# Modulation rows and a gate moved ahead into attention and S5, and one modulation row in another form

## The chip, the cores and the metric

The kernel runs on the 8 cores of one Trainium2 chip, each core on its own 64 of the 512 latent tokens. It is one launch in float32. The metric is the device time of the slowest core, in microseconds (us). A matrix product is a number of matmul instructions on TensorE (PE). VectorE is DVE, ScalarE is ACT, GpSimd is POOL, and SyncE (SP) issues most of the DMAs.

## The reference, cut to what matters

One layer of a backbone: three branches (attention, S5, Hyena convolution) read one input projection, sigmoid gates weigh them, and adaLN modulation comes from a conditioning vector `c`.

```python
mx = silu(c) @ ada_w + ada_b          # six rows of D = 1024: v = 0..3 of the kernel are rows 2..5
h  = modulate(rmsnorm(x, norm_mix), mx[0], mx[1])
z  = h @ w_in                         # columns: q, kv, rotary key, S5, Hyena, 3 gates
a_x = blocked_attend(q_x, k, v)       # 8 heads, 512 + 256 keys
s_x = s5_glu(s5_mixer(z_s5), w_glu)   # diagonal complex state space, both directions
e_x = hyena_mixer(z_hy, filters)      # order 2, FFT convolutions
merged = sum(sigmoid(gate_j) * (branch_j @ w_branch_j) for j in 0, 1, 2)
x = x + mx[2] * (merged @ w_out)
x = x + mx[5] * swiglu(modulate(rmsnorm(x, norm_ffn), mx[3], mx[4]))
return rmsnorm(x, final_norm)
```

The kernel computes `mx[0]` and `mx[1]` at its start; `mx[2]` to `mx[5]`, which it calls v = 0 to 3, are needed only after the branches have been merged.

## The kernel before

Each core computes keys, values, the S5 input and the Hyena input for all tokens, and queries, gates, merge and feed-forward for its own 64. The five engines run programs written out by hand, in a fixed order, that meet at semaphores; `phase_end(k)` is a barrier of TensorE, ScalarE and VectorE. The stages are: normalisation and input projection, Hyena input (phase 1), attention (phase 2), S5 (phase 3), the four half-width convolutions `CONVS` (phase 4), then merge, output projection and feed-forward.

**Weights.** All plain weights come in chunks of up to 1 MB, in the order of the list `plain`, through a ring of five slots of 8 KB per partition (chunk c in slot c modulo 5). SP issues a chunk's load once TensorE has closed the use of the chunk that had the slot. From the last of `w_branch_hy` on, sixteen more slots (`late_slots`, L335) join, each from the event named there on. Each SP wait holds all loads behind it.

**Products.** `own_product` (L556) multiplies the core's 64 tokens with a 1024-wide weight and uses both column halves of the array (`folded`, L553). `gate(j, b)` is such a product, with the output in PSUM bank b. `ada(v, b)` is one with `silx` (silu(c), copied to 64 columns). `ada_rows(v, b)` (L575) does the same sum in 32-column form with `silc`, into one 128x256 block; ScalarE copies that to SBUF (`arow`), and `ada_spread` (L588) spreads it to all tokens with two matmuls against `pick`. VectorE adds `ada_b` in `ada_out`.

**Attention.** It works in pairs p = 0 to 3: `keys(p)`, `scores(p)`, maximum and normalisation on VectorE, exponentials on ScalarE, transposes L883 and product with the values L895. ScalarE and VectorE evict `keys(p)` in turns (`keys_even`, `keys_odd`). ScalarE copies the rotary part of the keys (`krs`) into all four `kT` tiles after `keys_even(1)`. `second_gate` (L868) is a projection in pairs 2 and 3.

**S5.** For quarters q = 0 to 3 TensorE transposes the input matrices (`chunk_weights`, L933), forms chunk sums (`chunks`, L954) and inputs (`tokens_in`, L965). GpSimd makes the input matrices (`input_matrices(q)`, L2243), VectorE sums them up (`block_sums(q)`, L1973). Then VectorE runs the recurrence for quarters 2 and 3 and GpSimd that for quarters 0 and 1, each in `own_states`; TensorE waits for both before the output product L998:

```python
            pe.wait_ge(s["steps"], 1)
            pe.wait_ge(s["psteps"], 1)
            open_(1, "Y")
```

GpSimd starts its recurrence once `block_sums(1)` is done. `input_matrices(3)` wrote to the tiles of `input_matrices(0)`, so it stood in S5, behind their transposes.

**Convolutions.** For each `it`, TensorE makes signal spectra beside the taps of the next filter (`taps`), then `ada_rows`, then the next filter's spectra (`filter_spectrum`, L909), which wait for GpSimd's butterflies L2375 to L2380; `ada_spread` stands in their middle.

Of the kernel before, what the change touches and what calls it, by code (L numbers as in the profile page):

```python
# [21 lines left out]
ACT = mybir.ActivationFunctionType  # L22
# [4 lines left out]
P = 128  # L27
HP = P // 2
# [61 lines left out]
def build(nc, a, out):  # L90
# [3 lines left out]
    with ctx:  # L94
# [41 lines left out]
        silx = r("silx", [P, KD, HP])  # L136
# [95 lines left out]
        r = Region(R_U + 24 * K, END)  # L232
# [8 lines left out]
        lamw = r("lamw", [P, 14, NST])  # L241
        lam = {e: (lamw[:, 2 * i], lamw[:, 2 * i + 1]) for i, e in enumerate((1, 8, 64, 128, 256, 16, 32))}
# [25 lines left out]
        pms = ((pmr, pmi), (pmr1, pmi1), (pmr2, pmi2), (pmr, pmi))  # L268
# [60 lines left out]
        r = Region(END - 2 * K, END)  # L329
        arow = r("arow", [P, T // 2])  # L330
# [20 lines left out]
        ld = {n: sem("in_" + n) for n in ("small", "part0", "part1", "part2", "part3", "bias", "hyp", "sel", "uch", "s5", "s5b", "s5out", "krope", "ukv", "w3_0", "w3_1", "own",  # L351
# [75 lines left out]
        add(wrows(a["mla_w_uq"], 0, 2, 0, HEADS * QK), 2, HEADS * QK)  # L427
        add_pairs(a["w_in"], KD, O_GATE + 2 * D)
        for k in range(0, KD, 4):
            add(wrows(a["w_in"], k, 4, O_G2, W5), 4, W5)  # L430
        add_pairs(a["w_in"], KD, O_GATE + D)
        add_pairs(a[branch_w[0]], 4, 0)
        add_pairs(a["ada_w"], KD, 3 * D)
        add(wrows(a["s5_w_glu"], 0, 4, 0, W5), 4, W5)
        begin["window"] = {}
        for it in range(len(CONVS)):
# [4 lines left out]
            if it:  # L441
                add_pairs(a["ada_w"], KD, (0, 2, 4, 5)[it] * D)
# [58 lines left out]
        def _(pe):  # L501
# [69 lines left out]
            def ada(v, b):  # L571
                own_product(b, ("ada", v), lambda k: silx[:, k, :], KD)


# [13 lines left out]
            def ada_spread(v, b, count):  # L588
                pe.wait_ge(s["row"], count)
                open_(b, ("ada", v))  # L590
                for i in range(2):
                    ins = pe.matmul(bank(b, T // 2, i * (T // 2)), pick[:, i, :], arow[:, :], start=True, stop=True)
# [31 lines left out]
            pe.wait_ge(s["silu"], 2)  # L624
# [231 lines left out]
            keys(0)  # L856
            keys(1)
# [18 lines left out]
            for p in range(NPAIR):  # L876
                if p >= 2:
                    second_gate(p - 2)
# [47 lines left out]
            def chunk_weights(q):  # L926
                pe.wait_ge(s["pm"], (2, 3, 1, 4)[q])
                for part in range(2):
                    for d in range(2):
                        b = 2 + d  # L930
                        open_(b, ("WT", q, part, d))
                        for j in range(4):
                            ins = pe.transpose(bank(b, P, j * P), pms[q][part][:, 4 * d + j, :], ident)  # L933
# [128 lines left out]
            for it, (half_, o) in enumerate(CONVS):  # L1062
# [8 lines left out]
                if it < 3:  # L1071
                    ada_rows((0, 2, 3)[it], 5)
                if it + 1 < len(CONVS):
                    for j in range(4):
                        filter_spectrum(it + 1, j)
                        if j == 1:
                            if it == 0:
                                pe.wait_ge(ld["own"], 32)
# [1485 lines left out]
```

## Time and profile before

| | us |
|---|---|
| median of 3 runs | 582.23 (581.54 to 584.5) |
| the profiled execution | 579.56 |
| its longest span (core 3) | 577.8 |
| its other spans | 572.6 to 576.7 |
| TensorE busy | 468.8 (81% of the span) |
| VectorE, ScalarE, GpSimd busy | 280.7, 161.8, 166.0 |
| DMA | 111.99 MB, mean 194 GB/s |

The page gives each engine's busy share in 40 slices. TensorE is above 70% in nearly all of them; DMA is near full in the last twelve but one and has gaps in the middle. The chain that ended last is 49% TensorE, 23% VectorE, 12% DMA. A stage is read from TensorE's order of time: the idle time ahead of a group stands in brackets behind it, with what ended it. Where several semaphores end a wait, the row may say "issue". The filters and gates of a stage have fixed places in each engine's program, so a wait of one of them holds all that stands behind.

### The profile page before, as it was taken

To read this page: it belongs to the slowest core of one execution; us is meant where nothing else is said; L and a number is where in the kernel's file an instruction comes from. 1 tells how busy PE (TensorE), PEld (TensorE's weight loads), DVE (VectorE), ACT (ScalarE), POOL (GpSimd) and SP (SyncE) were. 2 spreads that over 40 slices of the span, in tenths; PEclk is the share of its full clock that TensorE was granted. 3 is DMA by queue.
4 is the path that set the end of the run, shared out by engine and by line. 5 is a ranking of instruction groups with operands and counts; after the bars stand their busy time and mean duration, and the time that the engine had idled before them with its cause. 6 is when DMAs were issued, how large, how long until landed. Compare 5 with 4: busy or idle time off the path is not lost.

```text
span 577.8 us, 7693 instructions; the slowest of 8 cores (572.6 to 577.8 us)
## 1 busy us (share of the span) xinstructions
PE 468.8 (81%) x2689; PEld 294.7 (51%) x2689; DVE 280.7 (49%) x592; ACT 161.8 (28%) x252; POOL 166.0 (29%) x241
## 2 busy tenths in 40 slices
PE   0378889977999875977878867889989996599994
PEld 0236667865687522444765425458768672233331
DVE  3458684176345534242788891177282683300102
ACT  3433633251432444422745202012011010210110
POOL 0000007882000008821827881651330600000000
PEclk9989999997999788889889996789989997989998
DMA  8993649641932031355052994266999299999992
GB/s 226 331 334 131 196 146 197 89 94 30 272 81 79 6 118 36 97 195 165 2 126 95 304 319 152 81 211 198 313 335 335 84 304 274 350 335 327 322 384 78
DMA packets 39298, 111.99 MB, mean 194 GB/s; under 512 B 2457, under 2 KB 13465, under 8 KB 35932
## 3 DMA queue, kind: packets, MB, share of 16 engines
q1 hardware_dynamic: 35168, 102.64, 55.2%
q10 hardware_dynamic: 4092, 8.86, 6.5%
q8 instruction: 21, 0.34, 0.2%
q14 instruction: 17, 0.14, 0.1%
HBM read 109.66 MB, written 0.26 MB: 190 GB/s over the span
## 4 chain that ended last, share of the span: by engine, by line
PE 49%; DVE 23%; DMA 12%; issue 5%; ACT 4%; POOLq 2%; POOL 2%; ACTq 1%; DVEq 1%; SPq 0%
PE PS L553 13%; PE PS L909 6%; DMA plain<-in_ada_w 4%; PE PS L546 3%; DMA plain<-in_ffn_w_down 3%; PE PS L547 3%; PE PS L548 3%; DMA xc<-in_xc 3%; DVE sz L1650 2%; DVE PS L1650 2%; DVE wlo L1653 1%; PE PS L954 1%; PE PS L852 1%; PE PS L868 1%; PE PS L789 1%
## 5 line engine op out<-in xcount | busy, mean ns | idle before, releaser
L553 PE MATMUL PS<-late_plain,mT 128*64 128x512 f32 (+1 forms) x184 | 38.6, 578 | 0.8 <-ACTq L1598 0.8
L546 PE MATMUL PS<-h_hi,whi 128*128 128x512 f32 x80 | 34.1, 427 | 2.6 <-DVE wlo L1653 2.6
L1653 DVE TENSOR_TENSOR wlo<-raw,whi 128x1024 fp32r<-128x1024 f32 (+1 forms) x14 | 17.5, 1249 | 38.1 <-ACT whi L1209 37.5
L547 PE MATMUL PS<-h_lo,whi 128*128 128x512 f32 x80 | 33.2, 415 | 0.0
L548 PE MATMUL PS<-h_hi,wlo 128*128 128x512 f32 x80 | 32.9, 411 | 0.0
L909 PE MATMUL PS<-tw,fw 128*128 128x256 f32 x128 | 31.1, 395 | 1.9 <-POOLq L2380 1.8
L909 PE MATMUL PS<-vtok,fw 128*128 128x256 f32 x128 | 30.3, 387 | 0.0
L2375 POOL TENSOR_TENSOR sd<-tw 128x512 f32<-128x512 f32 x8 | 10.1, 1268 | 68.2 <-DVEq L2103 67.9
L909 PEld LDWEIGHTS PS<-tw,fw 128*128 128x128 f32 x128 | 24.5, 196 | 8.8 <-POOLq L2380 3.7
L1650 DVE TENSOR_TENSOR tw<-PS,plain 128x512 f32<-128x512 f32 x16 | 11.1, 692 | 34.2 <-PE PS L1036 33.9
L2238 POOL TENSOR_TENSOR lpr<-lt 128x288 f32<-128x288 f32 x1 | 1.2, 1242 | 89.1 <-DVE ho L1783 89.1
L909 PEld LDWEIGHTS PS<-vtok,fw 128*128 128x128 f32 x128 | 23.5, 190 | 6.4 <-issue 3.5
L553 PEld LDWEIGHTS PS<-late_plain,mT 128*64 128x64 f32 x184 | 13.1, 141 | 25.3 <-issue 23.8
L2311 POOL MEMSET cbd<- 128x2048 f32 x1 | 1.8, 1804 | 82.6 <-ACTq L1212 82.6
L629 PE MATMUL PS<-ones,sqc 128*128 128x1 f32 x14 | 3.1, 354 | 24.1 <-ACT silx L1244 24.1
L1538 ACT ACTIVATE Gs<-PS,cst 128x512 f32<-128x512 f32 x16 | 11.0, 687 | 40.1 <-PE PS L909 40.1
L553 PE MATMUL PS<-plain,ho 128*64 128x512 f32 x96 | 22.2, 617 | 0.0
L1650 DVE TENSOR_TENSOR gF<-PS,gF 128x512 f32<-128x512 f32 (+1 forms) x3 | 1.9, 647 | 39.3 <-PE PS L553 38.7
L546 PEld LDWEIGHTS PS<-h_hi,whi 128*128 128x128 f32 x80 | 15.7, 196 | 8.2 <-DVE wlo L1653 3.5
L548 PEld LDWEIGHTS PS<-h_hi,wlo 128*128 128x128 f32 x80 | 15.5, 194 | 4.4
L547 PEld LDWEIGHTS PS<-h_lo,whi 128*128 128x128 f32 x80 | 15.6, 195 | 3.9
L612 PE MATMUL PS<-plain,silc 128*32 128x256 f32 x128 | 10.9, 477 | 7.7 <-DVE factor L1768 7.7
(376 smaller groups left out, 1069.1 us busy)
## 6 DMA issues: line engine op xcount, KB each, us to landing
plain<-in_ada_w SPq DMA_DIRECT2D x16, 1024.0 KB, 14.8
plain<-in_w_in SPq DMA_DIRECT2D x15, 1024.0 KB, 9.8
late_plain<-in_ffn_w_gu SPq DMA_DIRECT2D x13, 1024.0 KB, 20.6
plain<-in_ada_first SPq DMA_DIRECT2D x8, 1024.0 KB, 20.7
late_plain<-in_ffn_w_down SPq DMA_DIRECT2D x8, 1024.0 KB, 23.0
raw<-in_w_in SPq DMA_DIRECT2D x12, 512.0 KB, 6.4
late_plain<-in_ffn_w_gu SPq DMA_DIRECT2D x6, 768.0 KB, 19.5
plain<-in_window SPq DMA_DIRECT2D x4, 1024.0 KB, 9.8
```

Of the source, the lines that this page charges most:

```text
L546: pe.matmul(o, w[0], x[0], start=first, stop=False)
L547: pe.matmul(o, w[0], x[1], start=False, stop=False)
L548: return pe.matmul(o, w[1], x[0], start=False, stop=last)
L553: ins = pe.matmul(PS[half(hf), 512 * b:512 * b + n], x, w[hf], start=first, stop=last)
L612: ins = pe.matmul(PS[32 * g:32 * g + 32, 512 * b:512 * b + 2 * P], silc[:, k, :], w[:, k, :], start=(i == 0), stop=(i == 1))
L789: close(pe.matmul(bank(b), kvT[:, t * P:(t + 1) * P], ukv[:, :].rearrange("k (h c) -> k h c", h=HEADS)[:, :, NOPE:], start=True, stop=True ...
L852: ins = pe.matmul(PS[half(j), 512 * (b + part):512 * (b + part) + n], qT[:, p, half(j)], kT2[p % 2][j][:, k0:k0 + n], start=True, stop=True)
L909: ins = pe.matmul(bank(b, HC, i * HC), fw[:, i, k, js], x(k), start=(k == 0), stop=(k == 1))
L1538: ins = after().activation(Gs[:, j, :], bank(filter_bank(it, j)), ACT.Identity, scale=cst[:, col:col + 1])
L1650: return after().tensor_tensor(o, x, y, op)
L1653: return after().tensor_tensor(o, x, hi_.bitcast(F32), ALU.subtract)
L2375: pool.tensor_tensor(sd[:, 0:2, :], x[:, 0::2, :], x[:, 1::2, :], ALU.add)
```

## The change

Three things are changed.

- Gate 1 moves from the end of S5 to attention, behind `keys(0)`, in bank 5. Its sum is copied to SBUF there, and the Sigmoid of gates 1 and 2 is taken in S5.
- Row 1 is made by `ada_rows` in pair 1 of attention and spread in S5; `ada` and `silx` go away. Rows 0 and 2 are made in S5 and spread in convolutions 0 and 1. Row 3 is made in convolution 0 and spread in convolution 2. Each row has its own SBUF place (`row_at`), and `pick` is loaded at the start.
- `input_matrices(3)` gets tiles of its own (`pm3`) and runs in attention behind `input_matrices(1)`.

The list `plain` is ordered to match.

```diff
-        silx = r("silx", [P, KD, HP])
+        pm3 = [r("pm3_0", [P, 4, P])]
...
+        arows = r("arows", [P, 2, T // 2])
+        row_at = {1: arows[:, 0, :], 0: arows[:, 1, :], 2: tmp[1][:, 0:T // 2], 3: tmp[1][:, T // 2:T]}
...
+        pm3 += [tmp[i][:, :].rearrange("p (a n) -> p a n", n=P) for i in (1, 2)]
+        pm3.append(Region(R_U - 2 * K, R_U)("pm3_3", [P, 4, P]))
...
+        add_pairs(a["w_in"], KD, O_GATE + D)
         add_pairs(a["w_in"], KD, O_GATE + 2 * D)
+        add_pairs(a["ada_w"], KD, 3 * D)
         for k in range(0, KD, 4):
             add(wrows(a["w_in"], k, 4, O_G2, W5), 4, W5)
-        add_pairs(a["w_in"], KD, O_GATE + D)
         add_pairs(a[branch_w[0]], 4, 0)
-        add_pairs(a["ada_w"], KD, 3 * D)
+        add_pairs(a["ada_w"], KD, 2 * D)
+        add_pairs(a["ada_w"], KD, 4 * D)
...
-            if it:
-                add_pairs(a["ada_w"], KD, (0, 2, 4, 5)[it] * D)
+            if it == 1:
+                add_pairs(a["ada_w"], KD, 5 * D)
...
             keys(0)
+            gate(1, 5)
             keys(1)
...
             for p in range(NPAIR):
+                if p == 1:
+                    ada_rows(1, 0)
...
             tokens_in(3)
-            gate(1, 0)
             branch(0, 0)
+            ada_rows(0, 1)
             pe.wait_ge(ld["part0"], 32)
             signal_spectra(0)
-            ada(1, 0)
+            ada_rows(2, 0)
+            pe.wait_ge(ld["pick"], 16)
+            ada_spread(1, 0, 1)
...
-                if it < 3:
-                    ada_rows((0, 2, 3)[it], 5)
+                if it == 0:
+                    ada_rows(3, 5)
...
-                            ada_spread((0, 2, 3)[it], 5, it + 1)
+                            ada_spread((0, 2, 3)[it], 5, it + 2)
...
+            load(pick[:, :, :], a["ada_pick"], "pick")
-            after().activation(silx[:, :, :], cs[:, :, 0:1].to_broadcast([P, KD, HP]), ACT.Silu).then_inc(s["silu"], 1)
...
+            def row_out(v, b):
+                wait(act, ends["row", v])
+                copy(row_at[v], bank(b, T // 2)).then_inc(bank_free[b], 1)
+                wait(act, taken["row", v])
+                act.drain().then_inc(s["row"], 1)
...
             for pair in kT2:
                 for t in pair:
                     copy(t[NOPE:QK, :], krs[:, :]).then_inc(s["krT"], 1)
+            gate_kept(1, 5)
             outputs_in(0)
...
             for p in range(NPAIR):
+                if p == 1:
+                    row_out(1, 0)
...
-            gate_out(1, 0)
-            after().activation(gates[:, 2, :], gates[:, 2, :], ACT.Sigmoid)
             unit_out(("branch", 0), tmp[0][:, :])
+            row_out(0, 1)
+            after().activation(gates[:, 1:3, :], gates[:, 1:3, :], ACT.Sigmoid)
+            row_out(2, 0)
...
             input_matrices(1, scratch)
+            input_matrices(3, scratch)
             pool.wait_ge(s_phase, 6)
...
-            for part in range(2):
-                for d in range(2):
-                    wait(pool, ends[("WT", 0, part, d)])
-            input_matrices(3, scratch)
```

`gate_kept(j, b)` is the copy of a gate's PSUM bank to SBUF by ScalarE that gate 2 had before.

## Rows read from the trace of the kernel before

**Rows 1.** which cores are slowest: span and mean granted clock of each

```profile
core 3: 577.8 us, clock 0.929
core 4: 576.7 us, clock 0.921
```

**Rows 2.** TensorE in order of time, tail: start, length, op, [idle before <- releaser]

```profile
567.49 1.94 PE L553 MATMUL PS<-plain,aT 128*64 128x512 f32 x8 [0.52 <-DMA plain<-in_ffn_w_down]
```

**Rows 3.** TensorE in order of time, attention

```profile
217.28 1.51 PE L840 MATMUL PS<-kvT,ukv 128*64 128x512 f32 x8
222.38 2.14 PE L840 MATMUL PS<-kvT,ukv 128*64 128x512 f32 x8 [3.59 <-DVE kT L1925]
...
228.78 4.28 PE L852 MATMUL PS<-kT,qT 96*64 96x512 f32 x16 [2.41 <-issue]
...
250.66 1.54 PE L883 MATMUL PS<-cst,prob 128*128 128x128 f32 x6 [2.31 <-DVE prob L1943]
```

**Rows 4.** TensorE in order of time, S5

```profile
286.97 2.86 PE L954 MATMUL PS<-U,WT 128*64 128x96 f32 x64
...
314.08 7.09 PE L553 MATMUL PS<-plain,ho 128*64 128x512 f32 x32
...
348.71 3.79 PE L998 MATMUL PS<-bu,cbd 128*32 128x64 f32 x128 [7.74 <-issue]
```

**Rows 5.** GpSimd in order of time, S5, the recurrence

```profile
301.92 0.47 POOL L2342 TENSOR_TENSOR t5g<-Tsum,lamw 128x160 f32<-128x160 f32 x1 [9.72 <-DVEq L2007]
...
347.84 0.72 POOL L2352 TENSOR_TENSOR bu<-t5g,bu 128x256 f32<-128x256 f32 x1
```

**Rows 6.** TensorE in order of time, convolutions 1 and 2

```profile
419.33 2.80 PE L582 MATMUL PS<-plain,silc 128*32 128x256 f32 x48
424.11 1.60 PE L582 MATMUL PS<-plain,silc 128*32 128x256 f32 x16 [1.99 <-DMA plain<-in_ada_w]
425.65 4.83 PE L909 MATMUL PS<-tw,fw 128*128 128x256 f32 x16
...
453.98 3.66 PE L582 MATMUL PS<-plain,silc 128*32 128x256 f32 x64
458.35 3.72 PE L909 MATMUL PS<-tw,fw 128*128 128x256 f32 x16 [0.71 <-POOLq L2380]
```

**Rows 7.** ScalarE in order of time, attention

```profile
223.77 0.59 ACT L1216 ACTIVATE kT<-PS 64x512 f32<-64x512 f32 x1 [4.25 <-PE PS L840]
...
225.07 3.61 ACT L1216 ACTIVATE kT<-krs 32x768 f32<-32x768 f32 x4
```

**Rows 8.** GpSimd in order of time, S5, wait for the stage, fourth input matrices (first, last)

```profile
271.49 0.95 POOL L2319 MEMSET uTm<- 128x1024 f32 x1 [21.91 <-ACTq L1212]
...
275.25 1.06 POOL L2238 TENSOR_TENSOR t5g<-lpr,bbr 128x512 f32<-128x512 f32 x1 [0.97 <-PE PS L933]
...
290.84 1.36 POOL L2238 TENSOR_TENSOR pmi<-t5g,t5g 128x512 f32<-128x512 f32 x1
```

**Rows 9.** VectorE in order of time, S5, first and second block sums

```profile
284.15 1.34 DVE L1650 TENSOR_TENSOR sw<-sz,lamw 128x384 f32<-128x384 f32 x1 [0.43 <-DVE sz L1650]
...
293.41 0.29 DVE L1980 COPY So<-PS 128x128 f32<-128x128 f32 x1 [0.32 <-PE PS L933]
...
297.91 0.56 DVE L1650 TENSOR_TENSOR sw<-sz,lamw 128x384 f32<-128x384 f32 x1 [0.43 <-DVE sz L1650]
```

**Rows 10.** VectorE in order of time, attention, normalisations of pairs 0 and 1

```profile
234.66 1.17 DVE L1943 TENSOR_SCALAR prob<-prob,den 128x768 f32<-128x768 f32 x1
...
249.98 0.62 DVE L1943 TENSOR_SCALAR prob<-prob,den 128x768 f32<-128x768 f32 x1
```

**Rows 11.** ScalarE in order of time, start of the kernel

```profile
23.42 0.63 ACT L1244 ACTIVATE silx<-cst 128x512 f32<-128x512 f32 x1
```

**Rows 12.** TensorE in order of time, convolution 1, on core 1 and then core 4

```profile
420.64 3.72 PE L909 MATMUL PS<-tw,fw 128*128 128x256 f32 x16 [0.69 <-POOLq L2380]
...
424.04 1.07 PE L582 MATMUL PS<-plain,silc 128*32 128x256 f32 x16 [1.85 <-DMA plain<-in_ada_w]
```

More of the change, by code:

```diff
@@ L267, in build @@
         pmi2 = r("pmi2", [P, 8, P])
-        pms = ((pmr, pmi), (pmr1, pmi1), (pmr2, pmi2), (pmr, pmi))
+        pm3 += [tmp[i][:, :].rearrange("p (a n) -> p a n", n=P) for i in (1, 2)]
+        pm3.append(Region(R_U - 2 * K, R_U)("pm3_3", [P, 4, P]))
+        pms = tuple(tuple((x[:, 0:4, :], x[:, 4:8, :]) for x in pair) for pair in ((pmr, pmi), (pmr1, pmi1), (pmr2, pmi2)))
+        pms += (((pm3[0], pm3[1]), (pm3[2], pm3[3])),)
         r = Region(R_SPLIT, R_HC)
@@ L350, in build @@
         s_act, s_dve = sem("act_chain"), sem("dve_chain")
-        ld = {n: sem("in_" + n) for n in ("small", "part0", "part1", "part2", "part3", "bias", "hyp", "sel", "uch", "s5", "s5b", "s5out", "krope", "ukv", "w3_0", "w3_1", "own",
+        ld = {n: sem("in_" + n) for n in ("small", "part0", "part1", "part2", "part3", "bias", "hyp", "sel", "uch", "s5", "s5b", "s5out", "krope", "ukv", "w3_0", "w3_1", "own", "pick",
                                           "late", "out")}
@@ L591, in ada_spread @@
                 for i in range(2):
-                    ins = pe.matmul(bank(b, T // 2, i * (T // 2)), pick[:, i, :], arow[:, :], start=True, stop=True)
+                    ins = pe.matmul(bank(b, T // 2, i * (T // 2)), pick[:, i, :], row_at[v], start=True, stop=True)
                 close(ins, "own", ("ada", v))
@@ L932, in chunk_weights @@
                         for j in range(4):
-                            ins = pe.transpose(bank(b, P, j * P), pms[q][part][:, 4 * d + j, :], ident)
+                            ins = pe.transpose(bank(b, P, j * P), pms[q][part][d][:, j, :], ident)
                         close(ins, "s5", ("WT", q, part, d))
@@ L1385, in keys_even, with gate_kept @@
                     copy(kT2[p % 2][0][0:NOPE, k0:k0 + n], bank(part, n)[half(0)]).then_inc(s["kTa"], 1)
+            def gate_kept(j, b):
+                wait(act, ends["gate", j])
+                copy(gates[:, j, :], bank(b)).then_inc(bank_free[b], 1)
+                wait(act, taken["gate", j])
+            def row_out(v, b):
[3 more added lines that the diff above has]
+                act.drain().then_inc(s["row"], 1)
             def outputs_in(part):
@@ L1416, in _ @@
             outputs_in(1)
-            wait(act, ends["gate", 2])
-            copy(gates[:, 2, :], bank(1)).then_inc(bank_free[1], 1)
-            wait(act, taken["gate", 2])
+            gate_kept(2, 1)
             for p in range(NPAIR):
+                if p == 1:
+                    row_out(1, 0)
                 wait(act, ends["pT", p, 6])
@@ L1518, in _ @@
             phase_end(3)
-            load(pick[:, :, :], a["ada_pick"], "own")
             load(own_raw[:, :, :, :], a["dft_own"].rearrange("(j p) x t -> p j x t", p=P), "own")
@@ L1546, in _ @@
             for it, (half_, o) in enumerate(CONVS):
+                if it == 0:
+                    row_out(3, 5)
                 if it < 3:
-                    v = (0, 2, 3)[it]
-                    wait(act, ends["row", v])
-                    if it:
-                        wait(act, ends["ada", (0, 2)[it - 1]])
-                    copy(arow[:, :], bank(5, T // 2)).then_inc(bank_free[5], 1)
-                    wait(act, taken["row", v])
-                    act.drain().then_inc(s["row"], 1)
                     for j in range(4):
```

19 lines of the change are left out of this document (7 added, 12 removed).

## The prediction

> **What bounds the kernel now.** I read the spans of the cores first, then the chain of waits, then TensorE's order of time stage by stage with the idle time ahead of each group, and last the other engines wherever TensorE had waited for them.
>
> The time is that of the slowest core. Core 3 took 577.8 us and core 4 took 576.7 [rows 1]; the profiled execution as a whole took 579.56 us, 1.8 more than its longest span, and it lies 0.5% under the median of the runs, 582.23.
>
> The tail looks bound by DMA, but it isn't. In the last matrix product TensorE waits 0.52 us for a weight chunk of `ffn_w_down` on core 3 [rows 2], and every other piece of the feed-forward part follows the one before it. So a weight chunk that arrives earlier is worth at most that half microsecond at the end. The time can change only where TensorE waits before the tail, and there are three such places.
>
> In attention TensorE waits 3.59 us for VectorE between `keys(0)` and `keys(1)`, 2.41 us ahead of the scores, and 2.31 us for the probabilities of pair 1 [rows 3]. In S5 it waits 7.74 us ahead of the output product L998 [rows 4]. What releases it is GpSimd's half of the recurrence, whose last step runs from 347.84 to 348.56 [rows 5] (the row calls this idle time "issue"); VectorE's half has ended by then. In the convolutions the filter spectra wait for GpSimd's butterflies (0.71 us), and in convolution 1 the modulation rows wait 1.99 us for a chunk of `ada_w` first [rows 6].
>
> **The change, part by part.** The DMA ring delivers the same bytes through the same five slots; only the order of use differs.
>
> *Attention, gate 1 after `keys(0)`.* A gate is 32 matmul records, 7.09 us [rows 4]. Its four chunks are those that gate 2 had before, so they are loaded. `keys(0)` ends at 218.8 (217.28 + 1.51), the gate at 225.9, and `keys(1)` then starts 3.5 us later than 222.38, its start now [rows 3]. ScalarE evicts `keys_even(1)` before it makes the four rotary copies that the scores wait for, in order, in 3.61 us [rows 7]. With `keys(1)` at full clock its first part, two thirds of 1.51 us, is ready at 226.9; ScalarE's 223.77 becomes 227.0, and, as the second part no longer keeps it waiting, the copies end 3.1 us later. The scores wait for them: +3.1 us. The new eviction `gate_kept(1, 5)` (0.59 us, as any of 512 columns) stands behind those copies, beside the scores. Gate 2 needs chunks that now leave from 220.6 to 226, over ten microseconds ahead of their use.
>
> *Attention, row 1 in pair 1.* `ada_rows` costs 3.66 us [rows 6]. It goes where TensorE waits 2.31 us, so it adds 1.35; but `keys(1)` takes 1.51 us at the full clock where the half clock makes it 2.14 [rows 3], and the work behind today's pause runs at such a price. With no pause there, about 1.5 us comes back. I book −0.2. Attention in all: +2.9 us. The upper bound is the whole work with no cover, 7.1 + 3.7 = 10.8; the lower is +1.5, if no clock falls anywhere in the stage.
>
> *GpSimd makes the fourth input matrices in attention.* They run now from 275.25 to 292.2 in S5 [rows 8], beside VectorE's first `block_sums`, and there the same 384-element operation takes 1.34 us where it takes 0.56 once GpSimd is idle. From that operation to the first one of the second sums it is 9.3 us (284.15 to 293.41) where the second sums need 4.0 (297.91 to the end that lets GpSimd start at 301.92) [rows 5, 9]. Without GpSimd beside it the first sums end near 288.2. The next in line is then TensorE: `chunks(1)` ends at 289.8 (286.97 + 2.86) [rows 4]. So the second sums start at 290.0 and not at 293.41: −3.4 us. GpSimd's recurrence waits for these sums (9.72 us idle, start at 301.92) [rows 5], and it is the last to end. It moves up by the same 3.4 us, and so does L998; VectorE's half follows and stays earlier than GpSimd's. The sum needs no more of S5.
>
> *Where that work goes.* In attention GpSimd is idle after `input_matrices(1)`, from 249.6 on, for 21.91 us, until the S5 stage starts at 271.49 [rows 8]. The twelve operations took 17 us beside VectorE's sums, so they end by 267, ahead of the end of attention near 274. Beside GpSimd the normalisation of a pair took 1.17 us, without it 0.62 [rows 10]. That now hits pairs 1 to 3, at 0.55 each. Pair 1 is covered by the new `ada_rows`; in pairs 2 and 3 `second_gate` stands ahead of the transposes that wait for them: 0. Without that cover: 1.7 us. The Trainium skill, page "SBUF — State Buffer", section "Who interferes with whom", states that a VectorE operation in a 2-port mode and a GpSimd operation exclude each other for a whole instruction. By it each normalisation could wait out one GpSimd product; this is a rival below, and its price there is from rows.
>
> *S5, behind the recurrence.* Gate 1 (7.09) and `ada(1)` (the same form, 7.1) go away, and two `ada_rows` and a spread come in. TensorE has less to do there than before and waits for GpSimd anyway: 0. The eight `ada_w` chunks come through slots that attention and `branch(0)` free; SP's queue waits for each slot in turn, as now. The cover is today's 7.74 us of idle time, plus 14.2 that leave, less 3.66 twice and about 1 for the spread: 13.6 us. With that gone, a late chunk would cost what it costs in convolution 1, 2 us. ScalarE's longer Sigmoid and two row copies stand in the same pause: 0.
>
> *Convolution 0* keeps one `ada_rows` (v = 3 for v = 0), with chunks freed by the same events: 0.
>
> *Convolution 1.* The 64 records of `ada_rows` leave. TensorE comes free at 419.33. In convolution 2 the spectra start 4.37 us after the same point (453.98 to 458.35), released by the butterflies, and the work ahead of it is the same. So here they can start at about 423.6, not at 425.65: −2.0 us on core 3. They also ran at a lowered clock after the DMA wait (4.83 us against 3.72): −1.1. But now TensorE stands still for those 4.3 us. The trace shows the clock fall after shorter pauses: after 1.99 us, 16 row records took 1.60 in place of 0.92 and the spectra 4.83 in place of 3.72, together 1.8 us lost [rows 6]; after 3.59 and 2.41 us, 0.6 and 1.3 lost [rows 3]. I take the 1.8 of the same place: +1.8.
>
> *Convolution 2.* `ada_rows` ends at 457.6 and the butterflies at 458.3. Removing 3.66 us of covered work gains nothing; the pause grows from 0.71 to 4.4 us [rows 6] and costs a second +1.8. TensorE is the bound from there to the last signal spectra.
>
> *Start.* The `silx` activation (0.63 us) leaves and the issue of `pick` takes its place on ScalarE [rows 11]. Between the ends of 0 and −0.6 I take 0, as such an issue takes time on ScalarE too and TensorE waits there for VectorE's last sum of squares as well.
>
> *Tail.* Five chunks leave earlier, so the DMA wait goes: −0.5 on core 3, 0 elsewhere.
>
> **The sum** for core 3: 2.9 − 3.4 − 3.1 + 1.8 + 1.8 − 0.5 = −0.5, so 577.3. But the other cores had less to win in convolution 1. On core 1 the spectra waited for GpSimd and not for DMA; core 4, whose taps end within 0.1 us of core 3's, waited 1.85 us for DMA and started them at about 425.0, with the clock still up: 1.4 to win [rows 12]. Core 4: 2.9 − 3.4 − 1.4 + 1.8 + 1.8 = +1.7, so 578.4. It becomes the slowest, 0.6 above today's 577.8. The profiled execution would be 580.2, and the median 582.23 + 0.6 = **582.8 us**.
>
> **The rivals.**
> 1. *The clock holds* (faster). The fill in attention saves what I said, and the two pauses of 4.3 us leave the clock up, as the pause of 0.71 did. Both +1.8 vanish: 579.2; with attention at its lower bound, 577.8. For it: after 1.85 us of waiting on core 4 the 16 row records took 1.07 us, near the full clock [rows 12]. Against it: on core 3 each of the pauses of 1.99 to 3.59 us for which a row stands ended in slower records.
> 2. *The clock stays down* (slower). In each of the two pauses it falls late, and stays at 1.2 GHz through all 32 spectrum records behind, 3.72 + 3.62 us at full speed [rows 6, 12]. Each pause could then cost up to 7.3, and 3.8 if the fall lasts for half of them: 2.0 over the forecast in each, 586.8. For it: the first pause of attention was followed by a second fall at once. It decides from a loss of 3.2 us per pause.
> 3. *S5 gains nothing* (slower): the second sums wait for something else, such as TensorE's `chunks(1)`, no earlier than 293. Then 582.8 + 3.4 = 586.2. Against it: VectorE started those sums 3.6 us after `chunks(1)` had ended.
> 4. *The collision moves along* (same): the normalisations come on the path in attention, 3 × 0.55 = 1.7 us: 584.5. For it: they are SBUF to SBUF, and 1.17 was measured. Against it: the cover in each of the three pairs.
> 5. *It doesn't do what it says*: the `ada_w` chunks come late in S5, past the 13.6 us of slack, and hold TensorE at the price of convolution 1, 2.0: 584.8 (same). Against it: the whole slack would have to go.
>
> **How the numbers follow.** Forecast 0.43, rival 1 0.27, rival 2 0.14, rival 3 0.09, rival 4 0.05, rival 5 0.02. A measurement of this kernel can tell about 0.5% (2.9 us) from no change. Rival 1 is faster by more; forecast and rivals 4 and 5 are within it; 2 and 3 are slower: 0.27, 0.50, 0.23. The range takes in rivals 1 and 2: 577.8 to 587.0.
>
> **What would show it.** The scores of pair 0 some 3 us later after the stage's start; no GpSimd beside the first `block_sums`; from the stage's start to L998 73.8 us and not 77.2; the spectra of convolutions 1 and 2 after pauses of 4.3 us, with 16 records above 3.72 us; no DMA wait in the tail. I am wrong if attention grows by under 1 or over 5 us, or if these spectra still take 3.72 us.

## The result, and the profile after

| | before | after |
|---|---|---|
| median of 20 runs each, on one chip | 581.4 (579.25 to 584.88) | 585.54 (581.96 to 596.13) |
| ratio, with 95% interval | | 1.0064 (1.0044 to 1.0085) |
| the profiled execution | 579.56 | 588.02 |
| mean of the eight spans | 574.9 | 578.3 |

The changed kernel is 0.64% slower, about 3.7 us. The forecast was 582.8, +0.6. The time is inside the range, but the change is beyond the 2.9 us that I had called no change, and I had given "slower" 0.23. In some executions the cores of one half of the chip run longer at a lower clock; the ratios leave these out, and so do the medians of chips 2 and 3 below, while on chip 1 nearly all were of this kind, so that no ratio stands there.

The spans of the cores in the profiled execution come first. These are three of them:

```profile
core 3: 579.7 us, clock 0.920
core 4: 577.5 us, clock 0.931
...
core 6: 586.2 us, clock 0.918
```

Cores 3 and 4 grew by 1.9 and 0.8 us against [rows 1], where the text had −0.5 and +1.7. Core 6 sets the time of this execution, 6.5 us behind the next. That is not so in every one: over the 19 executions that the ratio counts seven of the eight cores are the slowest in turn, by 0.6 us in the median, and core 6 in three. This execution also lies 2.5 us above the median. So core 6 is read for where time can be lost, and the mean of the cores for what it costs. The places where time is lost are found by laying the stages side by side. Each number of this table is a difference between the starts of two groups of TensorE in order of time, as a mean over the eight cores:

| stage (mean of 8 cores, us) | before | after |
|---|---|---|
| start of attention to the scores of pair 0 | 13.2 | 16.2 |
| scores to the start of S5 | 42.2 | 43.6 |
| S5 to the output product (L998, now L1005) | 77.3 | 73.7 |
| inverse product of convolution 0 to the spectra of convolution 1 | 24.5 | 23.7 |
| these spectra to the inverse product of convolution 1 | 8.1 | 10.0 |
| the spectra of convolution 2 to the product behind them | 8.0 | 10.6 |

On core 6 the first two are 17.3 and 50.1, where they were 13.0 and 42.6. TensorE in attention on core 6:

```profile
217.71 8.26 PE L559 MATMUL PS<-plain,ho 128*64 128x512 f32 x32
225.80 1.46 PE L842 MATMUL PS<-kvT,ukv 128*64 128x512 f32 x8
...
231.76 5.39 PE L854 MATMUL PS<-kT,qT 96*64 96x512 f32 x16 [3.51 <-issue]
...
252.27 2.80 PE L584 MATMUL PS<-plain,silc 128*32 128x256 f32 x48
259.12 1.93 PE L584 MATMUL PS<-plain,silc 128*32 128x256 f32 x16 [4.06 <-DMA plain<-in_ada_w]
260.99 1.54 PE L888 MATMUL PS<-cst,prob 128*128 128x128 f32 x6
262.46 2.52 PE L842 MATMUL PS<-kvT,ukv 128*64 128x512 f32 x8
```

and on core 2, which has no such wait:

```profile
227.96 4.50 PE L854 MATMUL PS<-kT,qT 96*64 96x512 f32 x16 [3.51 <-issue]
...
245.89 3.66 PE L584 MATMUL PS<-plain,silc 128*32 128x256 f32 x64
...
250.28 1.51 PE L842 MATMUL PS<-kvT,ukv 128*64 128x512 f32 x8
```

Two losses stand there. Row 1 waits 4.06 us for its last chunk of `ada_w`, and the 30 records behind that wait run at 0.5 to 0.6 of the full rate. Six of the eight cores have this wait, with 0.41 to 4.06 us; their mean with the two others at zero is 1.3. The second is gate 1. On three cores (3, 6 and 7) it takes 8.26 to 8.37 us, and 7.04 on the others. There the clock is low at its start, in a place that was followed by idle time in [rows 3]. The windows of core 6 (length, busy time of TensorE, granted clock, DMA share, GB/s) show both stretches begin at half of the full clock, which is its level of 1.2 GHz:

```profile
217.00:219.00 2.00, 2.00 (x10) 0.50 0.20 80
219.00:226.00 7.00, 7.00 (x32) 0.92 0.40 97
259.00:262.00 3.00, 2.88 (x21) 0.50 1.03 316
```

SyncE on core 6 shows why the chunk is late (start, length from the first to the last issue, count):

```profile
241.74 3.80 SPq L2423 DMA_DIRECT2D plain<-in_ada_w  x3
246.89 6.88 SPq L2423 DMA_DIRECT2D plain<-in_w_in  x2
```

The last of the three is issued at 245.2, when gate 2 frees a slot, and it has landed at 259.1, 13.9 us later. TensorE wants it at 255.1. The page of the kernel before had told how long such a chunk takes (its last two numbers are KB each and the median us from issue to landing):

```profile
plain<-in_ada_w SPq DMA_DIRECT2D x16, 1024.0 KB, 14.8
```

S5 went as forecast. VectorE and then GpSimd on core 3, first sums, second sums, GpSimd's recurrence:

```profile
286.21 0.56 DVE L1662 TENSOR_TENSOR sw<-sz,lamw 128x384 f32<-128x384 f32 x1 [0.43 <-DVE sz L1662]
...
291.50 0.29 DVE L1992 COPY So<-PS 128x128 f32<-128x128 f32 x1 [1.50 <-PE PS L959]
```

```profile
259.19 1.26 POOL L2250 TENSOR_TENSOR pm<-t5g,t5g 128x512 f32<-128x512 f32 x1
273.42 0.95 POOL L2332 MEMSET uTm<- 128x1024 f32 x1 [12.96 <-ACTq L1217]
...
300.01 0.47 POOL L2351 TENSOR_TENSOR t5g<-Tsum,lamw 128x160 f32<-128x160 f32 x1 [23.80 <-DVEq L2019]
```

The operation that took 1.34 us in [rows 9] takes 0.56, and the second sums now wait 1.50 us for TensorE's `chunks(1)`, as the text had it. From the start of S5 (273.42) they begin after 18.1 us, where it was 21.9 (293.41 − 271.49, [rows 8, 9]).

The convolutions on core 3, the two groups that answer to the spectra in [rows 6]:

```profile
423.85 6.09 PE L914 MATMUL PS<-tw,fw 128*128 128x256 f32 x16 [4.24 <-POOLq L2389]
...
457.76 6.20 PE L914 MATMUL PS<-tw,fw 128*128 128x256 f32 x16 [4.24 <-POOLq L2389]
```

Both pauses are about as long as I had worked out (4.24 us, where I had 4.3 and 4.4), both are followed by slow records, and the 16 records take 2.4 and 2.5 us more than 3.72, where I had booked 1.8 in all. The windows of core 3 put it on the clock, 0.50 at the start of each group:

```profile
424.00:426.00 2.00, 2.00 (x5) 0.50 1.02 387
...
458.00:460.00 2.00, 2.00 (x5) 0.50 0.21 20
```

Part of the DMA waits has moved to S5, where they are covered; core 3 waits 3.51 us in row 0 and 1.67 in row 2 there, and then still stands idle ahead of the output product:

```profile
322.19 1.32 PE L584 MATMUL PS<-plain,silc 128*32 128x256 f32 x16 [3.51 <-DMA plain<-in_ada_w]
...
336.40 1.07 PE L584 MATMUL PS<-plain,silc 128*32 128x256 f32 x16 [1.67 <-DMA plain<-in_ada_w]
...
346.91 3.79 PE L1005 MATMUL PS<-bu,cbd 128*32 128x64 f32 x128 [7.69 <-issue]
```

### The profile page after: what moved, and what is told of

It is laid out like the page before. It is cut to its first block, busy times and chain, and to the rows that moved or that the text cites. A ratio compares the mean times of both kernels' runs of the same rounds, so it can differ in the third digit from the quotient of the medians.

```text
span 586.2 us, 7763 instructions; the slowest of 8 cores (574.1 to 586.2 us)
## 1 busy us (share of the span) xinstructions
PE 469.3 (80%) x2725; PEld 295.7 (50%) x2725; DVE 274.8 (47%) x592; ACT 162.0 (28%) x252; POOL 164.4 (28%) x241
## 3 DMA queue, kind: packets, MB, share of 16 engines
q1 hardware_dynamic: 35168, 102.64, 53.4%
## 4 chain that ended last, share of the span: by engine, by line
PE 58%; DVE 19%; DMA 6%; ACT 5%; issue 5%; POOLq 2%; POOL 2%; DVEq 1%; ACTq 1%; SPq 0%
PE PS L559 17%; PE PS L914 8%; PE PS L552 4%; PE PS L553 4%; PE PS L554 4%; DMA xc<-in_xc 3%; DMA plain<-in_ada_w 2%; PE PS L1096 2%; PE PS L1040 2%; DVE PS L1662 2%; PE PS L959 1%; DVE sz L1662 1%; DVE wlo L1665 1%; PE PS L871 1%; PE PS L854 1%
## 5 line engine op out<-in xcount | busy, mean ns | idle before, releaser
L914 PE MATMUL PS<-tw,fw 128*128 128x256 f32 x128 | 34.7, 429 | 9.5 <-POOLq L2389 9.4
L559 PE MATMUL PS<-late_plain,mT 128*64 128x512 f32 (+1 forms) x184 | 40.0, 595 | 0.9 <-ACTq L1610 0.8
L914 PEld LDWEIGHTS PS<-tw,fw 128*128 128x128 f32 x128 | 27.1, 217 | 16.9 <-POOLq L2389 11.6
L2384 POOL TENSOR_TENSOR sd<-tw 128x512 f32<-128x512 f32 x8 | 10.1, 1267 | 67.4 <-DVEq L2115 67.1
L584 PE MATMUL PS<-plain,silc 128*32 128x256 f32 x256 | 18.0, 429 | 11.0 <-DMA plain<-in_ada_w 10.1
L559 PEld LDWEIGHTS PS<-late_plain,mT 128*64 128x64 f32 x184 | 13.4, 144 | 26.4 <-issue 24.9
L584 PEld LDWEIGHTS PS<-plain,silc 128*32 128x32 f32 x256 | 8.4, 121 | 20.2 <-DMA plain<-in_ada_w 12.0
## 6 DMA issues: line engine op xcount, KB each, us to landing
late_plain<-in_ffn_w_down SPq DMA_DIRECT2D x8, 1024.0 KB, 17.3
```

The source lines that it names most:

```text
L559: ins = pe.matmul(PS[half(hf), 512 * b:512 * b + n], x, w[hf], start=first, stop=last)
L584: ins = pe.matmul(PS[32 * g:32 * g + 32, 512 * b:512 * b + n], silc[:, k, :], w[:, k % 2, g * n:(g + 1) * n], start=(k == 0), stop=(k == K ...
L914: ins = pe.matmul(bank(b, HC, i * HC), fw[:, i, k, js], x(k), start=(k == 0), stop=(k == 1))
L2384: pool.tensor_tensor(sd[:, 0:2, :], x[:, 0::2, :], x[:, 1::2, :], ALU.add)
```

## The experiments

**Theory A**: the gain of S5 is real (3.6 us) and lies on the path; it is given back by gate 1 in attention, by the wait for row 1's last chunk, and by two pauses whose price is TensorE's clock. Its rivals are named with each run. The runs were made on three chips. Each has the kernel before beside it, and a time is compared only within one chip. The number of executions behind a median stands in brackets. On chip 1 the executions of one kernel lie 4 to 10 us apart, so differences of 1 to 2 us can't be told from none there. The diffs leave out the matching order of `plain` and of ScalarE's copies.

| kernel | median | before beside it | ratio (95%) |
|---|---|---|---|
| chip 1: the changed kernel | 601.81 (8) | 598.49 (11) | |
| only GpSimd's matrices | 595.63 (8) | | |
| gate 1 back in S5 | 603.19 (9) | | |
| GpSimd's matrices back in S5 | 604.34 (8) | | |
| chip 2: the changed kernel | 588.16 (3) | 581.27 (12) | 1.0165 (1.0073 to 1.0258) |
| with the two pauses filled | 584.34 (7) | | 1.0055 (1.0009 to 1.0102) |
| row 1 in S5 | 598.22 (3) | | 1.0256 (1.0164 to 1.0348) |
| only GpSimd's matrices | 578.7 (2) | | 0.9956 (0.9893 to 1.0019) |
| chip 3: rows 0, 2, 3 in the convolutions | 587.88 (9) | 588.13 (27) | 0.9996 (0.9972 to 1.0021) |
| and row 1 in S5 | 588.47 (11) | | 1.0011 (0.9984 to 1.0038) |
| only GpSimd's matrices, four pauses filled | 589.6 (8) | | 1.0027 (0.9996 to 1.0058) |
| only GpSimd's matrices | 587.85 (9) | | 0.9967 (0.9938 to 0.9995) |

The stages of the same kernels in their profiled executions, means over the eight cores as above (att1: start of attention to scores, att2: scores to S5, s5: S5 to the output product, conv1 and conv2: the spectra of convolutions 1 and 2 to what follows). The kernel before was not profiled on chips 1 to 3; its stages are those of the first table.

| kernel | att1 | att2 | s5 | conv1 | conv2 |
|---|---|---|---|---|---|
| before | 13.2 | 42.2 | 77.3 | 8.1 | 8.0 |
| changed | 16.2 | 43.6 | 73.7 | 10.0 | 10.6 |
| changed, chip 1 | 15.9 | 43.6 | 74.5 | 10.1 | 10.3 |
| changed, chip 2 | 17.0 | 46.8 | 74.8 | 9.8 | 10.4 |
| only GpSimd's, chip 1 | 13.6 | 42.9 | 73.4 | 8.0 | 8.0 |
| only GpSimd's, chip 2 | 13.3 | 42.5 | 74.0 | 8.0 | 8.0 |
| only GpSimd's, chip 3 | 13.4 | 41.9 | 73.8 | 7.9 | 8.0 |
| gate 1 back in S5 | 13.6 | 43.8 | 76.8 | 10.2 | 10.3 |
| GpSimd's matrices back | 16.4 | 43.3 | 77.3 | 10.1 | 10.1 |
| two pauses filled | 15.8 | 43.4 | 74.2 | 7.9 | 8.0 |
| row 1 in S5 | 16.7 | 44.3 | 83.2 | 9.9 | 10.4 |
| rows 0, 2, 3 in the convolutions | 16.2 | 42.3 | 74.0 | 7.9 | 8.0 |
| and row 1 in S5 | 16.0 | 43.0 | 74.0 | 7.9 | 8.0 |
| only GpSimd's, four pauses filled | 14.2 | 39.2 | 79.7 | 7.9 | 8.0 |

**The mark.** The changed kernel as it is, on chips 1 and 2.

> The changed kernel again, beside the kernel before on the same chip, as the mark for the other runs. My account (A): GpSimd's move gives 3.4 us in S5; gate 1 in attention costs 2 to 4; each of the two pauses of 4.3 us in the convolutions costs 1.7 to 2.6 in clock; and a DMA wait of 0.4 to 4 us ahead of the last chunk of row 1 in pair 1 hits most cores and sets which one is slowest. Sum over the slowest core: +3 to +5 us against before. The rival (B), that the loss is one odd profiled core: within 1.5 us of before.

> The changed kernel once more, as the mark for the three that run on this chip beside it. Theory A: 3 to 5 us slower than the kernel before. Rival B (the two are equal): within 1.5 us. By stages, A: 15.6 us from the stage of attention to the scores, 73 to 74 us from the start of S5 to L1005, 9.6 to 10.7 us from the spectra of convolution 1 to what follows them and 10.4 to 10.7 in convolution 2; on the slowest core a wait of 2 to 4 us for the last chunk of row 1 in pair 1.

Slower by 3.3 us (601.81 against 598.49) and by 1.65% with a wide interval. The direction holds on every chip. One part of the expectation fell: the wait for row 1 does not set which core is slowest. The slowest core of both profiled executions (core 2) has no such wait, and on chip 2 only three cores have one, of 0.20 to 0.83 us. Attention took 63.8 us there as a mean, with gate 1 at 7.04 to 8.96 us, so that group is read by its stages more than by its medians.

**Only GpSimd's matrices.** Gate 1 goes back to S5, rows 0, 2 and 3 to the convolutions; row 1 is made as a row, in S5. Of the change there are left:

```diff
             input_matrices(1, scratch)
+            input_matrices(3, scratch)
```

> Only GpSimd's fourth input matrices move to attention; gate 1 and row 1 are in S5 (row 1 in the 32-column form), rows 0, 2 and 3 in the convolutions, as before. A: faster than before by 3.0 to 3.8 us; from the start of S5 to L998 73.7 us and not 77.2, attention as before (55 us; the normalisations 0.55 us longer but covered). Rival C, the collision moves into attention: gain 1.5 us or less, attention 1.7 us longer.

> Of the change only GpSimd's fourth input matrices in attention (and row 1 as a row, in S5); gate 1 in S5 and rows 0, 2 and 3 in the convolutions, as before. Theory A: 2.5 to 3.5 us faster than the kernel before and 6 to 7.5 faster than the changed one, as on the first chip (2.9 and 6.2); all of it from the start of S5 to the output product (73.3 instead of 77.2 us). Rival C (the gain is given back in other stages on an undisturbed chip): 1 us or less faster than the kernel before.

> Only GpSimd's matrices ahead (and row 1 as a row, in S5), once more, as the mark for the three others. Theory A: 2.5 to 3.5 us faster than the kernel before. Rival C: within 1 us of it.

(The line brings four tiles of its own for the fourth matrices.) It was 2.9 us faster than the kernel before on chip 1 and 6.2 faster than the changed one, 0.44% faster on chip 2 (two executions, and an interval that reaches 1) and 0.33% on chip 3 (0.9938 to 0.9995). Theory A holds in its stage: s5 is 73.4 to 74.0 in place of 77.3, on all three chips. Of the 3.5 us, 1.9 arrive in the time on chip 3, a little under what was expected. The mean of the eight spans shows the gain more clearly than the slowest core does: over the same executions it falls from 582.4 to 579.2 us on chip 3 and from 575.1 to 571.9 on chip 2, by 3.2 us on both. Of all the versions this one alone is faster than the kernel before. The rival, that attention pays it back, falls: att1 plus att2 is 55.3 to 56.5 us, where it was 55.4.

**GpSimd's matrices back.** The converse, in the changed kernel:

```diff
-            input_matrices(3, scratch)
...
             pool.drain().then_inc(s["uTm"], 1)
+            for part in range(2):
+                for d in range(2):
+                    wait(pool, ends[("WT", 0, part, d)])
+            input_matrices(3, scratch)
```

> The changed kernel with GpSimd's fourth input matrices back in S5, behind the transposes of the first. A: 3.4 us slower than the changed kernel, S5 back at 77.2 us, attention unchanged to 0.5 us. Rival C: under 2 us slower, since attention would win back what the collision costs there.

2.5 us slower than the changed kernel, between the 3.4 of theory A and the bound of its rival; s5 is 77.3 again, with 76.8 to 77.9 on every core. VectorE on core 3 is slow in the same place as in [rows 9], with GpSimd's products, of which the first row shows one, beside it, and no longer slow once they have ended:

```profile
291.00 1.06 POOL L2250 TENSOR_TENSOR t5g<-lpr,bbr 128x512 f32<-128x512 f32 x1
291.14 1.33 DVE L1662 TENSOR_TENSOR sw<-sz,lamw 128x384 f32<-128x384 f32 x1 [0.43 <-DVE sz L1662]
...
304.90 0.56 DVE L1662 TENSOR_TENSOR sw<-sz,lamw 128x384 f32<-128x384 f32 x1 [0.43 <-DVE sz L1662]
```

Taken away in one kernel and put back in another, GpSimd's products bring the long first sums with them each time, so the collision is their cause. The Trainium skill, page "SBUF — State Buffer", section "Who interferes with whom", says that a VectorE instruction with two SBUF inputs contends with a GpSimd instruction that reads SBUF; these rows agree (1.33 us beside GpSimd, 0.56 without it).

**Gate 1 back in S5**, the rest of the change left in.

```diff
             keys(0)
-            gate(1, 5)
...
             tokens_in(3)
+            gate(1, 0)
```

> The changed kernel with gate 1 back in S5, its chunks behind those of the second gate. A: scores back at 13.1 to 13.6 us after the start of attention, no DMA wait for row 1 (its chunks leave one gate earlier in the ring), S5 still 73.7 us; against the changed kernel -3 to -6 us, about level with before. If the gate was free in attention: 0 against the changed kernel.

This expectation fell. Attention gave back 2.3 us ahead of the scores (att1 13.6), but the time was 1.4 us longer than the changed kernel's, which is no clear difference, and not 3 to 6 shorter. Six of the eight cores also still waited for row 1's last chunk, by 0.32 to 3.29 us, where none was expected: gate 1 isn't what makes it late. The stage s5 is 76.8, where the changed kernel has 74.5 on that chip and the one with only GpSimd's matrices 73.4. TensorE in S5 on core 3:

```profile
328.81 1.07 PE L584 MATMUL PS<-plain,silc 128*32 128x256 f32 x16 [1.12 <-DMA plain<-in_ada_w]
331.88 1.41 PE L584 MATMUL PS<-plain,silc 128*32 128x256 f32 x16 [2.00 <-DMA plain<-in_ada_w]
334.86 1.94 PE L584 MATMUL PS<-plain,silc 128*32 128x256 f32 x16 [1.57 <-DMA plain<-in_ada_w]
338.18 1.94 PE L584 MATMUL PS<-plain,silc 128*32 128x256 f32 x16 [1.38 <-DMA plain<-in_ada_w]
340.04 8.85 PE L913 MATMUL PS<-vtok,fw 128*128 128x256 f32 x32
348.82 4.41 PE L584 MATMUL PS<-plain,silc 128*32 128x256 f32 x64
...
355.12 3.76 PE L1005 MATMUL PS<-bu,cbd 128*32 128x64 f32 x128
```

All four chunks of row 0 are waited for, and L1005 has no idle time ahead of it any more, on any core. S5 before held eight chunks of 1 MB beside the branch's (gate 1 and `ada(1)`); with rows 0 and 2 in their place it is eight again, and here it is twelve. The four more use up the slack that I had counted as time of TensorE (13.6 us).

**Row 1 in S5**, gate 1 left in attention.

```diff
-                if p == 1:
-                    ada_rows(1, 0)
...
             ada_rows(2, 0)
+            ada_rows(1, 0)
```

> The changed kernel with row 1 made in S5, behind rows 0 and 2, and no longer in pair 1 of attention; gate 1 stays in attention. Theory A (what row 1 costs in attention is the wait for its last chunk, on the slowest core 4 us with the lowered clock behind it, and the work itself is covered): no DMA wait in attention, the slowest core 3 to 5 us earlier at the start of S5, a core that had no such wait 0 to 1 earlier. In S5 the third row needs 4 more chunks ahead of L1005: if they arrive within the pause of 7.6 us the kernel is 3 us faster than the changed one; rival E (the DMA rings can't bring them in time, as with gate 1 back in S5): from the start of S5 to L1005 75 to 80 us instead of 73.7, and the whole within 1.5 us of the changed kernel or slower.

Rival E holds, beyond its numbers. In attention no core waits for DMA, as expected; att1 plus att2 is 61.0 us against 63.8, of which the short waits of the changed kernel on this chip explain little. In S5 there are twelve chunks again, s5 is 83.2 on average and 87.7 on core 0, and TensorE in S5 there is:

```profile
351.14 1.93 PE L584 MATMUL PS<-plain,silc 128*32 128x256 f32 x16 [3.65 <-DMA plain<-in_ada_w]
...
359.63 1.93 PE L584 MATMUL PS<-plain,silc 128*32 128x256 f32 x16 [4.14 <-DMA plain<-in_ada_w]
...
364.19 3.79 PE L1004 MATMUL PS<-bu,cbd 128*32 128x64 f32 x128
```

Between 310 and 355 us the 16 DMA engines of that core were busy for 0.78 of the time at 245 GB/s. At that rate the four chunks of a row are 17 us of DMA, while TensorE needs 3.66 us for them: there TensorE's waits in S5 end with the landing of a chunk, and not with GpSimd. Four chunks more in S5 cost 8.4 us on average here (83.2 against 74.8), and up to 6.3 on a core with gate 1 back (79.7 against 73.4).

**The two pauses filled.** The changed kernel with matmuls that nobody reads.

```diff
+                if it in (1, 2):
+                    fill(5, 4)
                 if it + 1 < len(CONVS):
...
+            def fill(b, n):
+                pe.wait_ge(bank_free[b], uses[b])
+                for _ in range(n):
+                    pe.matmul(bank(b), ones[:, :], fw[:, 0, 0, :], start=True, stop=True)
```

> The changed kernel with four matmuls of 512 columns, whose result nobody reads, issued into the free bank 5 in each of the two new pauses of 4.2 us (convolutions 1 and 2); nothing is left out. Theory A (the pauses cost what they do through TensorE's clock): 16 spectrum records take 3.72 us again in both, from these spectra to the signal spectra it is 7.9 to 8.3 us instead of 9.6 to 10.7, and the kernel is 3.5 to 4.5 us faster than the changed one, at the level of the kernel before. Rival D (the spectra are slow for another reason, as GpSimd or a DMA releasing them piece by piece): the records stay above 5 us and the time within 1 us of the changed kernel.

TensorE on core 3:

```profile
418.86 3.60 PE L600 MATMUL PS<-fw,ones 128*128 128x512 f32 x8
423.27 3.72 PE L919 MATMUL PS<-tw,fw 128*128 128x256 f32 x16 [0.82 <-POOLq L2396]
...
454.83 3.72 PE L919 MATMUL PS<-tw,fw 128*128 128x256 f32 x16 [0.82 <-POOLq L2396]
```

The spectra wait for the same engine, with 0.82 us of idle time left, and take 3.72 us at a granted clock of 1.00 throughout; conv1 and conv2 are 7.9 and 8.0 on all eight cores. That is 2.0 and 2.4 us less than in the changed kernel on this chip, 4.4 in all, so the pauses' price is the clock. Rival D falls. The two stretches behind give part of it back: from the product behind conv2 to the last signal spectra it is 3.2 us in place of 3.0, and from there to the product of the last branch 16.9 in place of 16.0, so that 3.3 are left. The medians differ by 3.8. The ratio falls from 1.0165 to 1.0055; the intervals of the two overlap, so the time alone wouldn't prove it.

**Rows 0, 2 and 3 in the convolutions**, gate 1 and row 1 left in attention.

```diff
-                if it == 0:
-                    ada_rows(3, 5)
+                if it < 3:
+                    ada_rows((0, 2, 3)[it], 5)
```

> The changed kernel with rows 0, 2 and 3 made in convolutions 0, 1 and 2 again; gate 1 and row 1 stay in attention, GpSimd's matrices too. Theory A (the two pauses of 4.2 us, and nothing else, are what the earlier rows cost): 16 spectrum records at 3.72 us again, 7.9 to 9 us behind them in convolution 1 and 8.0 in convolution 2; the kernel is 3 to 4 us faster than the changed one and within 1.5 us of the kernel before. Attention stays as in the changed kernel, about 2.4 us longer to the scores and a wait for the last chunk of row 1 on some cores. Rival F (the earlier chunks hold up S5 as well): another 1 us or more from the start of S5 to L1005.

As theory A has it: equal to the kernel before (0.9996), conv1 and conv2 at 7.9 and 8.0, s5 at 74.0. So real work in the pauses does what the fill did. Rival F falls. The changed kernel wasn't run on this chip, so the 3 to 4 us expected against it were not measured.

**The same, and row 1 in S5.** What is left of the change is gate 1 in attention and GpSimd's matrices.

```diff
-                if p == 1:
-                    ada_rows(1, 0)
...
             signal_spectra(0)
+            ada_rows(1, 0)
```

> As the run with rows 0, 2 and 3 in the convolutions, and row 1 in S5 as well: of the change there are left gate 1 in attention and GpSimd's matrices. Theory A (row 1 in pair 1 costs what its last chunk's wait costs, gate 1 costs 2.4 us ahead of the scores): no DMA wait in attention, from the start of attention to S5 57 to 59 us on every core, the slowest core 2 to 4 us earlier than with row 1 in attention; within 1 us of the kernel before, slower by 2 to 3 us than with gate 1 in S5. Rival G (gate 1 is what brings the chunks late, with row 1 or without): waits for DMA stay in attention and no core gains over 1 us.

Half of theory A holds. No core waits for DMA in attention any more, but nothing is gained by it: 1.0011 against 0.9996, and att1 plus att2 is 59.0 against 58.5. TensorE on core 1 has its pause of pair 1 back, with slow records behind it, as in [rows 3]:

```profile
251.41 1.54 PE L884 MATMUL PS<-cst,prob 128*128 128x128 f32 x6 [3.11 <-DVE prob L1946]
252.88 2.42 PE L840 MATMUL PS<-kvT,ukv 128*64 128x512 f32 x8
```

So row 1 covers a pause that costs about as much as row 1 itself. It is free where its chunk arrives in time, and on this chip the waits were short (0.66 to 1.13 us, on five cores). Against the kernel with only GpSimd's matrices, gate 1 in attention is what remains: 1.0011 against 0.9967, 2.6 us, and att1 is 2.6 us longer. That agrees, though the intervals of the two overlap. Rival G falls too: gate 1 alone brings no wait for DMA, and row 1 waited without it.

**Four pauses filled**, in the kernel with only GpSimd's matrices.

```diff
             keys(0)
+            fill(5, 22)
             keys(1)
             s5_outputs(0)
+            fill(5, 16)
...
             ada_spread(1, 0, 1)
+            fill(1, 60)
...
             close(ins, "s5", "Y")
+            fill(0, 16)
```

> Only GpSimd's matrices ahead (and row 1 as a row, in S5), with matmuls of 128 columns whose result nobody reads in four pauses of TensorE: 22 behind the first keys and 16 ahead of the scores in attention, 60 ahead of the output product of S5 and 16 behind it; nothing is left out. Theory A (each of these pauses costs time through the lowered clock behind it): the scores of pairs 0 and 1 take 3.8 us or less instead of 4.2 to 5.4, the second keys 1.5 instead of 2.1 to 2.8; 1.5 to 3 us faster than without them. Rival H (ScalarE and VectorE set the time there, a faster TensorE only waits longer): the records are faster and the time the same within 1 us.

TensorE on core 1, attention and S5:

```profile
217.47 5.18 PE L598 MATMUL PS<-cst,ones 128*128 128x128 f32 x44
222.58 1.51 PE L845 MATMUL PS<-kvT,ukv 128*64 128x512 f32 x8
...
228.60 2.80 PE L857 MATMUL PS<-kT,qT 96*64 96x512 f32 x16
...
332.16 14.96 PE L598 MATMUL PS<-cst,ones 128*128 128x128 f32 x120
347.05 3.76 PE L1008 MATMUL PS<-bu,cbd 128*32 128x64 f32 x128
```

and the kernel without the fill, also on core 1:

```profile
223.78 2.83 PE L840 MATMUL PS<-kvT,ukv 128*64 128x512 f32 x8 [3.18 <-DVE kT L1928]
...
230.86 5.39 PE L852 MATMUL PS<-kT,qT 96*64 96x512 f32 x16 [2.42 <-issue]
...
346.31 3.79 PE L1000 MATMUL PS<-bu,cbd 128*32 128x64 f32 x128 [6.74 <-issue]
```

The fill was twice as long as I had sized it: each float32 matmul of the code is two records, so 60 became 120 and took 14.96 us, well over the pause of 6.74. The stage s5 grew by 5.9 us and the kernel got slower, 1.0027 against 0.9967. In attention the fill paid, though it was too long there as well: the scores take 2.80 us in place of 5.39, the second keys 1.51 in place of 2.83, and att1 plus att2 is 53.4 against 55.3. Rival H falls in attention. That the kernel would gain about 1.9 us with this part alone is worked out from these stages (5.9 − 1.9 = 4.0, and the two ratios differ by 3.5 us); it was not run.

## Why the prediction was right or wrong

1. *Attention, gate 1: +3.1.* Right in kind and size on average: +3.0 in the table, +2.2 on the cores without a slow stretch, +4.3 on the three whose clock was low at the gate's start. Taking gate 1 away again shows it by itself (2.3 to 2.6).
2. *Attention, row 1: −0.2.* **This step failed.** As work it is free, as I had it: with no wait core 2 took 40.9 us from the scores to S5, less than before (41.6), and without row 1 nothing is gained. What was left out is its four chunks. I had counted those of gate 2 and of S5, and booked this step with no price for DMA; the page of the kernel before gave 14.8 us from issue to landing, and the last chunk leaves some 10 us ahead of its use. From the scores to S5 it is 1.3 us longer on average, where I had −0.2, and the mean wait is 1.3. On core 6 of the profiled execution it is 4.06 us with a lowered clock behind it: att1 plus att2 is 67.4 us there, 11.8 more than before, where the forecast for attention was 2.9 and the upper bound 10.8. That this wait sets the time in general isn't shown: the slowest cores of the changed kernel's profiles on chips 1 and 2 had none, and taking row 1 out of attention on chip 3 gained nothing.
3. *S5: −3.4.* Right, in size (−3.6) and by the named mechanism: the first sums at full rate, then a wait for `chunks(1)`. Rival 3 falls.
4. *Cover in S5.* Enough in the changed kernel, where row 0 and row 2 wait for DMA and 7.69 us of idle time remain. The size of 13.6 us was wrong: I had counted TensorE's time, and the two kernels with four more chunks show that the supply of chunks ends earlier. Rival 5 is therefore not what happened here but what lay next to it.
5. *Convolutions 1 and 2: +1.8 each.* The second is mis-sized: the table has +1.9 and +2.6. The filled pauses put them at 2.0 and 2.4 on their chip, of which 1.1 comes back behind. I had taken the price of a 1.99 us pause for one of 4.24. Both rivals on the clock fall: it didn't hold, and a loss of 2.6 stays below the 3.2 from which "stays down" decided.
6. *Convolution 1: −2.0 − 1.1 on core 3.* The DMA wait is gone on all cores. On average it was worth 0.8 us ahead of the spectra: six cores had had it, with 0.55 to 2.23 us, but only on three did it put the spectra off by more than 1 us. On core 3 it was 2.0 (25.7 to 23.7), as forecast.
7. *Tail −0.5 on core 3*: the wait is gone, and from the transposes of `gF` to the last normalisation it is 24.4 us after 25.3, −0.9.
8. *Normalisations beside GpSimd* (rival 4): hidden. The one of pair 1 takes 0.92 us on core 3 (0.62 in [rows 10]), and TensorE doesn't wait for it in the changed kernel.
9. *Which core sets the time.* I had read the costs off cores 3 and 4 of one execution, as these were its slowest, and forecast +0.6 from them. As the slowest core changes from one execution to the next, the mean core was the better guide: with 0.8 us for the wait in convolution 1 my own terms give 2.9 − 3.4 − 0.8 + 1.8 + 1.8 = +2.3 for it. That core 3 comes out near its forecast is luck: it starts attention 4.6 us earlier than before and takes 6.6 longer for it (62.2 against 55.6). That the time lies inside the range is owed in part to the room left for rival 2, and the 0.23 for "slower" stood for rivals 2 and 3, neither of which came.

The sum for the average core: +3.0 +1.3 −3.6 −0.8 +1.9 +2.6 = +4.4. Attention also starts 1.2 us earlier on average, for which no cause is shown, and from the output product to the inverse product of convolution 0 it is 0.6 longer, and behind the convolutions 0.3 shorter; with these the mean span grew by 3.4, within rounding. The time of the slowest core grew by about as much, 3.7.

Two things stay open. From the transposes of `h2F` to those of `gF` it takes 40.2 to 40.5 us on four of the cores before and 41.7 or 41.8 on the others, and on all of them after. What differs is the clock at the start of the gate and up products, here on core 3, before in the window from 3.4 us behind their first record on and after in the one from 4.0 us on:

```profile
511.00:513.00 2.00, 2.00 (x14) 1.00 1.02 342
...
513.00:515.00 2.00, 2.00 (x10) 0.74 0.96 311
```

Why it comes back later is not shown. And an order of chunks that brings row 1's last one earlier, with the row left in pair 1, was not tried.

## What to carry to other kernels

Work that is moved into an idle stretch takes its transfers along: for each chunk, put the time between the event that frees its slot and its first use beside the time to landing on the page, and count what the stage can be supplied with, not only how long the engine is idle. Work that seems to be hidden may be what keeps the clock up: taking 3.7 us of it out of a pause cost about 2 us, and unread matmuls in its place brought most of that back. A forecast for the slowest core of one execution is weak where that core changes from one execution to the next; work out the mean core beside it. And do the parts of a change one by one: here one of three was worth having.

## What was not expected of the hardware

A pause of 4.24 us raised the 16 records behind it from 3.72 to between 6.09 and 6.20 us on core 3, in two places, and with matmuls of 3.60 us inside the pause they took 3.72 again. The supply of a chunk varied from core to core in one execution: the same chunk of row 1 was in time on two cores and 4.06 us late on a third.
